# Layer 1's bf16 state copied by GpSimd instead of ScalarE, at the head of each step

## The chip, the cores and the metric

One Trainium2 chip; the kernel runs on its 8 cores, one prompt sequence and sixteen sample sequences to a core, with nothing passed between cores. The metric is the device time in microseconds (us) of the slowest core. TensorE is called PE here as in the profile, VectorE DVE, ScalarE ACT, GpSimd POOL and SyncE SP.

## The reference, cut to what matters

Two decoder layers, each with a mixer and a gated MLP. Layer 1's mixer is a gated linear recurrence with a 128x128 state for each of 8 heads. The change touches only how that state is rounded to bf16 for the matmul with the queries.

```python
def step(s, inp):                      # per chunk of tokens
    qc, kc, lfc, vc = inp
    b = jnp.cumsum(lfc, axis=1)
    q_t = qc * jnp.exp(b)
    k_t = kc * jnp.exp(-b)
    scores = jnp.where(causal, jnp.einsum('bihd,bjhd->bhij', q_t, k_t), 0.0)
    o = jnp.einsum('bhij,bjhe->bihe', scores, vc) + jnp.einsum('bihd,bhde->bihe', q_t, s)
    b_last = b[:, -1]
    s = jnp.exp(b_last)[..., None] * s + jnp.einsum('bjhd,bjhe->bhde', kc * jnp.exp(b_last[:, None] - b), vc)
    return s, o
...
o = o * lax.rsqrt(jnp.mean(o * o, axis=-1, keepdims=True) + NORM_EPS) * norm_w.astype(F32)
o = o.reshape(bsz, l, HG_WIDTH) * jax.nn.silu(g)
```

## The kernel before

The 2048 prompt tokens of a core are worked through in two segments of 1024; the first also carries 64 sample tokens, so that its 1088 columns go in three column chunks (384, 384, 320) and those of the second in two (512, 512). In each segment the stages are layer 0's mixer, its MLP, layer 1's mixer (the functions named `hg_`), its MLP and the final norm.

Layer 1's mixer takes its 8 heads in two groups of four (g = 0 and 1). A group needs 19 items of projection work: V (values), F (forget gate), Q (queries), T (transposed keys), G (output gate), in the order that `hg_items` lists. Then its recurrence runs in 16 steps of 64 tokens (`ch`), two steps to a 128-token block `p`.

The order is written out by hand for each engine and is the same in both segments. First come the items of g = 0 alone. Then, in the stretch that is called the overlap here, step j of g = 0 is paired with item j of g = 1, for j = 0 to 15, and items 16 to 18 (G1, G2, G3) follow alone. The pairs are: V0, F0, F1, V1, Q0, F2, V2, Q1, T0, F3, Q2, T1, Q3, T2, G0, T3. Last come the 16 steps of g = 1 (the tail); in segment 0 two sample units stand behind each of them. DVE, ACT and POOL take the step first and then the item, PE the item first and then the step.

What an engine does in step ch, in its order:

- DVE (`hg_step_dve`, L2315 on): the state `Shg` of four heads becomes decay times state plus the product of keys and values, in four instructions (L2328), which signal `h_st`. They wait for PE's `h_kv` of this step and for the bf16 copy of the step before (`h_s16`), as that reads what they overwrite. In even steps a mask (L2304) and, from step 4 on, the scaling by the norm of block p - 2 (L2311, `h_on`) follow.
- ACT (`hg_step_act`, L2265 on): waits for `h_st` of this step and for the matmuls of the step before, copies the four heads of `Shg` to bf16 (L2273, 128x512, `h_s16`), into `Shgb` and `odd16` by turns. In even steps the square of block p - 1 (L2262, `h_sq`) follows, in odd steps the Ln and Exp that make its norm (L2292, L2294, `h_rs`).
- PE (`hg_step_pe`, L2211 on): the output of this step (L2234, L2235, `h_o`) with the copy of the step before and, in even steps, behind `h_on` of block p - 2, which frees the bank; then the next step's keys by values (L2195, `h_kv`), and by turns scores (L2178) or the sum of squares (L2254, `h_ss`), which waits for `h_sq`.
- POOL (`hg_step_pool`, L2350 on): in even steps from 4 on, the product with the gate (L2346, `h_out`), behind `h_on`.

What an item asks: an F item is an exp for each column chunk (L2042) and three instructions over all columns (L2044, L2046, L2048) on ACT, then a scan on DVE (L2073), four or five instructions. F2 and F3 wait on ACT for DVE's keys (L2098, `h_kk`) and POOL's cast (L2146, `h_kt`) of the head two before. A Q item is two exps on ACT (L2055, L2057), a product for each chunk (L2086), L2088 and L2098 on DVE, and two small copies (L2142, L2144) and the cast L2146 on POOL. V items are copies from PSUM on ACT (L2032), G items silus (L2027). The matmuls of F, Q and G are L2015, of V L2006, T's transposes L2128. In this stretch PE has two PSUM banks for the items' chunks, by turns: a third chunk waits until the first has been read. POOL also issues the weight loads of the ring (L585), each behind the matmuls of an item that free its slot.

Of the kernel before, what the change touches and what calls it, by code (L numbers as in the profile page):

```python
# [119 lines left out]
def flat(ap):  # L120
    return ap.rearrange("p a b -> p (a b)")
# [1796 lines left out]
HH = 4  # L1918
# [241 lines left out]
def hg_state16(K, g, ch):  # L2160

    return K.Shgb[:, HH * g:HH * g + HH, :] if ch % 2 == 0 else K.L.odd16
# [94 lines left out]
def hg_sq_act(K, seg, g, p):  # L2257
    S, L = K.S, K.L
    K.act.wait_ge(S["h_o"], seg, g, 2 * p + 1)
    if p > 0 or g > 0:  # L2260
        K.act.wait_ge(S["h_ss"], seg, *((g, p - 1) if p > 0 else (0, 7)))
    K.nc.scalar.activation(out=L.sqb, in_=K.ps[hg_obank(g, p)], func=AF.Square).then_inc(S["h_sq"](seg, g, p), 1)  # L2262


def hg_step_act(K, seg, g, ch):  # L2265
    S, L = K.S, K.L
    p, half = ch // 2, ch % 2
    K.act.wait_ge(S["h_st"], seg, g, ch)
    if ch > 0:
        K.act.wait_ge(S["h_o"], seg, g, ch - 1)  # L2270
    elif g > 0:
        K.act.wait_ge(S["h_o"], seg, 0, 15)
    K.nc.scalar.copy(out=flat(hg_state16(K, g, ch + 1)), in_=flat(K.Shg[:, HH * g:HH * g + HH, :])).then_inc(S["h_s16"](seg, g, ch), 1)  # L2273
    if half == 0 and p > 0:
        hg_sq_act(K, seg, g, p - 1)
    if half == 1 and p > 0:
        hg_rstd_act(K, seg, g, p - 1)
# [7 lines left out]
def hg_rstd_act(K, seg, g, p):  # L2285
    S, L = K.S, K.L
    a = K.nc.scalar.activation
    K.act.wait_ge(S["h_ss"], seg, g, p)
    n, rstd = 8 * g + p, L.otmp[p % 2]
    if n >= 2:  # L2290
        K.act.wait_ge(S["h_out"], seg, (n - 2) // 8, (n - 2) % 8)
    a(out=rstd, in_=K.ps[7], func=AF.Ln, bias=const(K, "eps"), scale=1.0 / 128).then_inc(S["h_rl"](seg, g, p), 1)  # L2292
    K.act.wait_ge(S["h_rl"], seg, g, p)
    a(out=rstd, in_=rstd, func=AF.Exp, scale=-0.5).then_inc(S["h_rs"](seg, g, p), 1)  # L2294
# [47 lines left out]
def hg_out_pool(K, seg, g, p):  # L2342
    L = K.L
    y = L.yT[:, HH * g:HH * g + HH, p * 128:(p + 1) * 128].rearrange("p h (q i) -> p h q i", q=2)
    K.pool.wait_ge(K.S["h_on"], seg, g, p)
    K.nc.gpsimd.tensor_tensor(out=y, in0=L.otmp[p % 2].rearrange("p (q h i) -> p h q i", q=2, h=HH), in1=y, op=ALU.mult).then_inc(  # L2346
        K.S["h_out"](seg, g, p), 1)


def hg_step_pool(K, seg, g, ch):  # L2350
    p, half = ch // 2, ch % 2
    if half == 0 and p >= 2:
        hg_out_pool(K, seg, g, p - 2)

# [212 lines left out]
def hg_act(K, seg):  # L2567
    for kind, i in hg_items(seg):
        hg_proj_act(K, seg, 0, kind, i)
    for (kind, i), ch in hg_plan(seg):  # L2570
        if ch is not None:
            hg_step_act(K, seg, 0, ch)
        hg_proj_act(K, seg, 1, kind, i)
    hg_last_act(K, seg, 0)
    for ch in range(16):
        hg_step_act(K, seg, 1, ch)
        if seg == 0 and ch in (7, 15):
            hgs_last_act(K, ch // 15)
    hg_last_act(K, seg, 1)
# [33 lines left out]
def hg_pool(K, seg):  # L2613
    for kind, i in hg_items(seg):
        hg_proj_pool(K, seg, 0, kind, i)
        hg_next_pool(K, seg, 0, kind, i)
    for (kind, i), ch in hg_plan(seg):
        if ch is not None:
            hg_step_pool(K, seg, 0, ch)
        hg_proj_pool(K, seg, 1, kind, i)  # L2620
        hg_next_pool(K, seg, 1, kind, i)
    hg_last_pool(K, seg, 0)
    for ch in range(16):
        hg_step_pool(K, seg, 1, ch)
        if seg == 0 and ch in (7, 15):
            hgs_last_pool(K, ch // 15)
    hg_last_pool(K, seg, 1)
# [466 lines left out]
```

## Time and profile before

| | us |
|---|---|
| median of 3 runs (2346.98 to 2350.56) | 2349.29 |
| the profiled execution | 2350.12 |
| its span on the slowest core (core 5) | 2348.6 |
| spans of the eight cores | 2333.1 to 2348.6 |
| busy in the span: PE, DVE, ACT, POOL | 1943.4, 1196.9, 994.1, 328.5 |

Some 1.5 us of the profiled execution lie outside its span. A busy time in this profile is the union of an engine's instructions; a row of waits says how long an engine stood before an instruction and whose end released it; the chain of work that ended last leads from the last instruction back to the first. Only a wait that lies on that chain costs time. The granted clock (PEclk) is a share of full speed, 1.00 being 2.4 GHz.

### The profile page before, as it was taken

How to read it: one execution, taken by the hardware profiler on the slowest of the kernel's cores; microseconds unless marked ns; L12 is line 12 of the kernel's file. 1: busy time of each engine (PE TensorE's matmuls, PEld its weight loads, DVE VectorE, ACT ScalarE, POOL GpSimd, SP SyncE). 2: the span in 40 equal slices, each digit the busy share in tenths (PEclk: the TensorE clock that was granted, in tenths of full speed). 3: DMA queues.
4: the chain of work that ended last, by engine and by line, in shares of the span. 5: the costliest groups of instructions: out<-in, count | busy, mean ns of one | idle time of the engine just before them, and what ended most of it. 6: DMA issues, size and time to landing. Idle time of an engine off the chain costs nothing.

```text
span 2348.6 us, 33226 instructions; the slowest of 8 cores (2333.1 to 2348.6 us)
## 1 busy us (share of the span) xinstructions
PE 1943.4 (83%) x10953; PEld 1074.0 (46%) x10953; DVE 1196.9 (51%) x2424; ACT 994.1 (42%) x1879; POOL 328.5 (14%) x442
## 2 busy tenths in 40 slices
PE   2576879999998688789999586499999878699996
PEld 0243555666554346556666133234444433334442
DVE  6867446664252435446651478266633434456622
ACT  2245515664154431136651354445532554445521
POOL 4845000000010110010000005000000111110000
PEclk9877659999998775579999698599999987599998
DMA  6042365441622214425414940444425312044323
GB/s 151 19 74 93 86 145 94 73 70 32 94 46 36 36 41 131 116 58 100 73 37 79 276 81 1 86 78 76 70 38 85 69 28 36 10 85 75 64 48 99
DMA packets 118070, 175.62 MB, mean 75 GB/s; under 512 B 14720, under 2 KB 86528, under 8 KB 117120
## 3 DMA queue, kind: packets, MB, share of 16 engines
q0 software_dynamic: 27360, 105.92, 27.1%
q1 hardware_dynamic: 82096, 63.38, 9.5%
q10 hardware_dynamic: 8448, 4.20, 0.6%
q8 instruction: 93, 1.52, 0.3%
q14 instruction: 73, 0.60, 0.1%
HBM read 246.02 MB, written 32.76 MB: 119 GB/s over the span
## 4 chain that ended last, share of the span: by engine, by line
PE 62%; DVE 15%; ACT 8%; issue 6%; DMA 4%; POOL 3%; SPq 1%; DVEq 0%; ACTq 0%; POOLq 0%
PE ps L373 26%; PE ps L427 12%; PE ps L2015 4%; PE ps L277 4%; PE ps L2417 2%; DVE arena L253 2%; PE ps L884 2%; DMA xT<-xp 2%; PE ps L2006 2%; DVE Shg L2328 1%; PE ps L1384 1%; PE ps L2235 1%; PE ps L2234 1%; DVE arena L2073 1%; DVE arena L226 1%
## 5 line engine op out<-in xcount | busy, mean ns | idle before, releaser
L373 PE MATMUL ps<-arena 128*128 128x384 bf16 (+2 forms) x3520 | 632.3, 342 | 2.9 <-DVE arena L253 2.8
L373 PEld LDWEIGHTS ps<-arena 128*128 128x128 bf16 x3520 | 344.6, 98 | 290.0 <-issue 9.5
L427 PE MATMUL ps<-arena 128*128 128x384 bf16 (+2 forms) x1760 | 317.9, 343 | 4.2 <-DMA arena<-wd 4.2
L427 PEld LDWEIGHTS ps<-arena 128*128 128x128 bf16 x1760 | 172.6, 98 | 148.0 <-issue 7.0
L245 ACT ACTIVATE arena<-xT 128x384 bf16<-128x384 f32 (+2 forms) x160 | 87.8, 554 | 337.5 <-DVE xT L449 247.3
L2015 PE MATMUL ps<-arena 128*128 128x384 bf16 (+2 forms) x960 | 200.5, 370 | 32.0 <-DVE arena L2086 17.3
L514 DVE SCALAR_TENSOR_TENSOR arena<-arena,consts_sb 128x512 f32<-128x512 f32 (+2 forms) x176 | 131.9, 750 | 180.8 <-ACT arena L485 180.8
L492 ACT ACTIVATE arena<-arena 128x512 f32<-128x512 f32 (+2 forms) x176 | 112.9, 644 | 133.3 <-DVE arena L517 101.0
L449 DVE TENSOR_TENSOR xT<-xT,ps 128x384 f32<-128x384 f32 (+2 forms) x80 | 47.0, 593 | 230.4 <-PE ps L427 230.2
L475 ACT COPY arena<-ps 128x384 f32<-128x384 f32 (+2 forms) x220 | 110.3, 501 | 123.3 <-PE ps L373 121.8
L485 ACT ACTIVATE arena<-ps,consts_sb 128x384 f32<-128x384 f32 (+2 forms) x220 | 157.5, 716 | 0.0
L2015 PEld LDWEIGHTS ps<-arena 128*128 128x128 bf16 x960 | 97.8, 105 | 124.8 <-issue 58.4
L517 DVE SCALAR_TENSOR_TENSOR arena<-arena,consts_sb 128x512 f32<-128x512 f32 (+2 forms) x176 | 132.2, 751 | 19.4 <-DVE arena L514 1.4
L277 PE MATMUL ps<-arena 128*128 128x384 bf16 (+2 forms) x640 | 122.3, 354 | 16.4 <-POOL arena L2346 8.8
L313 POOL DMA_DIRECT2D arena<-wgu x88 | 46.6, 530 | 635.8 <-PE ps L373 461.1
L884 PE MATMUL ps<-arena 128*128 128x384 bf16 (+2 forms) x480 | 106.8, 370 | 28.4 <-DVE arena L226 20.0
L533 DVE TENSOR_TENSOR arena<-arena,ps 128x384 bf16<-128x384 f32 (+2 forms) x220 | 122.2, 589 | 15.2 <-ACT arena L492 14.4
L1384 PE MATMUL ps<-arena 128*128 128x512 bf16 (+1 forms) x272 | 86.6, 489 | 29.9 <-ACT arena L1494 29.6
L2328 DVE SCALAR_TENSOR_TENSOR Shg<-Shg,arena,ps 128x128 f32<-128x128 f32 x256 | 71.4, 340 | 76.3 <-PE ps L2195 71.3
L253 DVE SCALAR_TENSOR_TENSOR arena<-xT,consts_sb,arena 128x384 bf16<-128x384 f32 (+5 forms) x160 | 94.6, 652 | 29.5 <-ACT arena L204 29.5
L2234 PE MATMUL ps<-arena 64*128 64x64 bf16 x256 | 56.5, 221 | 55.3 <-DVE arena L2311 51.9
L277 PEld LDWEIGHTS ps<-arena 128*128 128x128 bf16 x640 | 64.2, 101 | 73.7 <-issue 25.5
(251 smaller groups left out, 2454.3 us busy)
## 6 DMA issues: line engine op xcount, KB each, us to landing
arena<-wgu POOLq DMA_DIRECT2D x88, 512.0 KB, 6.1
arena<-wd POOLq DMA_DIRECT2D x32, 704.0 KB, 7.8
arena<-wc POOLq DMA_DIRECT2D x32, 512.0 KB, 7.0
arena<-wab POOLq DMA_DIRECT2D x20, 512.0 KB, 12.2
arena<-wo POOLq DMA_DIRECT2D x16, 512.0 KB, 6.2
arena<-hg SPq DMA_DIRECT2D x32, 256.0 KB, 3.1
hg_s<-arena SPq DMA_DIRECT2D x32, 256.0 KB, 2.5
arena<-ret SPq DMA_DIRECT2D x16, 256.0 KB, 4.5
```

Of the source, the lines that this page charges most:

```text
L253: K.nc.vector.scalar_tensor_tensor(out=K.L.hT[:, k, c0:c0 + n], in0=K.xT[:, k, c0:c0 + n], scalar=K.consts[:, nwo + k:nwo + k + 1], in1=K. ...
L277: ins = K.nc.tensor.matmul(K.ps[out_bank(m)][:, 0:n], lhsT=w[:, mo % 2, k, :], rhs=yT[:, k, c0:c0 + n], start=k == 0, stop=k == KT - 1)
L373: ins = nc.tensor.matmul(K.ps[3 * u + ci][:, 0:n], lhsT=w[:, u, k, :], rhs=L.hT[:, k, c0:c0 + n], start=k == 0, stop=k == KT - 1)
L427: ins = K.nc.tensor.matmul(K.ps[b][:, 0:n], lhsT=w[:, f, :], rhs=L.actT[:, f, c0:c0 + n], start=f == 0, stop=f == FT - 1)
L475: nc.scalar.copy(out=gb[:, 2 + c0:2 + c0 + n1], in_=K.ps[ci][:, 0:n1]).then_inc(S["f_copy"](seg, layer, f, ci), 1)
L485: nc.scalar.activation(out=cb[:, c0:c0 + n], in_=K.ps[ci][:, 0:n], func=AF.Identity, bias=K.consts[:, cbo + f:cbo + f + 1], scale=K.consts ...
L492: nc.scalar.activation(out=sb[:, a:a + m], in_=cb[:, a:a + m], func=AF.Silu).then_inc(S["f_silu"](seg, layer, f, pi), 1)
L514: v.scalar_tensor_tensor(out=cb[:, a:a + n], in0=gb[:, 1 + a:1 + a + n], scalar=w1, in1=cb[:, a:a + n], op0=ALU.mult, op1=ALU.add).then_in ...
L517: ins = v.scalar_tensor_tensor(out=cb[:, a:a + n], in0=gb[:, a:a + n], scalar=w0, in1=cb[:, a:a + n], op0=ALU.mult, op1=ALU.add)
L533: v.tensor_tensor(out=L.actT[:, f, c0:c0 + n], in0=sb[:, c0:c0 + n], in1=K.ps[3 + ci][:, 0:n], op=ALU.mult).then_inc(S["f_act"](seg, layer ...
L884: ins = K.nc.tensor.matmul(K.ps[ab_bank(j, ci)][:, 0:n], lhsT=w[:, j % 2, k, :], rhs=L.hT[:, k, c0:c0 + n], start=k == 0, stop=k == KT - 1)
L2015: ins = K.nc.tensor.matmul(K.ps[bank][:, 0:n], lhsT=w[:, i % 2, k, :], rhs=L.hT[:, k, c0:c0 + n], start=k == 0, stop=k == KT - 1)
```

## The change

The ScalarE copy of the state, with the waits ahead of it, is taken out of `hg_step_act`; the same copy with the same waits stands at the head of `hg_step_pool`, on GpSimd. The signal `h_s16` and all who wait for it stay. In POOL's order the copy of step j stands ahead of that step's gate product and of item j's copies, cast and weight load; in ACT's order the square or norm of step j and the instructions of item j no longer stand behind `h_st` of step j.

```diff
 def hg_step_act(K, seg, g, ch):
     S, L = K.S, K.L
     p, half = ch // 2, ch % 2
-    K.act.wait_ge(S["h_st"], seg, g, ch)
-    if ch > 0:
-        K.act.wait_ge(S["h_o"], seg, g, ch - 1)
-    elif g > 0:
-        K.act.wait_ge(S["h_o"], seg, 0, 15)
-    K.nc.scalar.copy(out=flat(hg_state16(K, g, ch + 1)), in_=flat(K.Shg[:, HH * g:HH * g + HH, :])).then_inc(S["h_s16"](seg, g, ch), 1)
     if half == 0 and p > 0:
         hg_sq_act(K, seg, g, p - 1)
     if half == 1 and p > 0:
...
 def hg_step_pool(K, seg, g, ch):
+    S = K.S
     p, half = ch // 2, ch % 2
+    K.pool.wait_ge(S["h_st"], seg, g, ch)
+    if ch > 0:
+        K.pool.wait_ge(S["h_o"], seg, g, ch - 1)
+    elif g > 0:
+        K.pool.wait_ge(S["h_o"], seg, 0, 15)
+    K.nc.gpsimd.tensor_copy(out=flat(hg_state16(K, g, ch + 1)), in_=flat(K.Shg[:, HH * g:HH * g + HH, :])).then_inc(S["h_s16"](seg, g, ch), 1)
     if half == 0 and p >= 2:
         hg_out_pool(K, seg, g, p - 2)
```

## Rows read from the trace of the kernel before

**Rows 1.** Stretches on core 5: us, busy of each engine (instructions), PEclk, DMA share, GB/s.
```profile
716.00:866.00 150.00, 113.53 (x658) 60.98 (x656) 55.84 (x135) 65.14 (x94) 19.26 (x27) 0.78 0.16 29
866.00:1018.00 152.00, 112.61 (x675) 91.00 (x673) 71.20 (x245) 30.04 (x52) 11.69 (x11) 0.52 0.41 111
...
1880.00:1997.00 117.00, 91.14 (x493) 43.44 (x491) 49.80 (x108) 60.19 (x82) 17.88 (x22) 0.84 0.18 32
1997.00:2058.00 61.00, 37.56 (x265) 21.84 (x265) 26.82 (x81) 26.29 (x43) 9.92 (x9) 0.51 0.03 10
```

**Rows 2.** Waits, 716 to 866: engine, line, releaser: total, times, longest.
```profile
ACT Shgb L2273 <- DVE Shg L2328: 36.0, 8, 8.6
DVE arena L2073 <- ACT arena L2048: 35.5, 4, 9.4
...
ACT arena L2273 <- DVE Shg L2328: 22.4, 6, 7.4
```

**Rows 3.** Waits, 1880 to 1997.
```profile
DVE arena L2073 <- ACT arena L2048: 28.2, 4, 8.6
```

**Rows 4.** ACT in order of time, step 2 and F1, segment 0: start, us, instruction.
```profile
737.92 0.62 ACT L2273 CAST arena<-Shg 128x512 bf16<-128x512 f32 x1 [3.88 <-DVE Shg L2328]
...
741.95 0.44 ACT L2042 ACTIVATE arena<-ps 128x320 f32<-128x320 f32 x1 [2.15 <-PE ps L2015]
742.48 1.20 ACT L2044 ACTIVATE arena<-arena,consts_sb 128x1088 f32<-128x1088 f32 x1
```

**Rows 5.** DVE in order of time, behind F1, segment 0.
```profile
746.37 2.62 DVE L2073 TENSOR_TENSOR_SCAN arena<-arena 128x256 f32<-128x256 bf16 x5 [8.26 <-ACT arena L2048]
748.90 1.09 DVE L2328 SCALAR_TENSOR_TENSOR Shg<-Shg,arena,ps 128x128 f32<-128x128 f32 x4
```

**Rows 6.** PE in order of time: third chunks of F0 and F1, third tile of V1.
```profile
728.37 1.25 PE L2015 MATMUL ps<-arena 128*128 128x320 bf16 x8 [1.30 <-ACT arena L2042]
...
739.56 2.29 PE L2015 MATMUL ps<-arena 128*128 128x320 bf16 x8 [5.58 <-ACT arena L2042]
...
752.69 3.47 PE L2006 MATMUL ps<-arena 128*128 128x512 bf16 x8 [2.52 <-ACT arena L2032]
```

**Rows 7.** DVE, state updates of steps 4, 6, 8 and 15 of the overlap, segment 0.
```profile
757.73 1.12 DVE L2328 SCALAR_TENSOR_TENSOR Shg<-Shg,arena,ps 128x128 f32<-128x128 f32 x4 [7.73 <-PE ps L2195]
...
780.48 1.09 DVE L2328 SCALAR_TENSOR_TENSOR Shg<-Shg,arena,ps 128x128 f32<-128x128 f32 x4
...
798.47 1.10 DVE L2328 SCALAR_TENSOR_TENSOR Shg<-Shg,arena,ps 128x128 f32<-128x128 f32 x4
...
850.27 1.12 DVE L2328 SCALAR_TENSOR_TENSOR Shg<-Shg,arena,ps 128x128 f32<-128x128 f32 x4 [6.61 <-PE ps L2195]
```

**Rows 8.** DVE, state updates of steps 3, 4 and 15 of the overlap, segment 1.
```profile
1899.46 1.10 DVE L2328 SCALAR_TENSOR_TENSOR Shg<-Shg,arena,ps 128x128 f32<-128x128 f32 x4
1908.16 1.12 DVE L2328 SCALAR_TENSOR_TENSOR Shg<-Shg,arena,ps 128x128 f32<-128x128 f32 x4 [7.60 <-PE ps L2195]
...
1980.20 1.12 DVE L2328 SCALAR_TENSOR_TENSOR Shg<-Shg,arena,ps 128x128 f32<-128x128 f32 x4 [1.88 <-PE ps L2195]
```

**Rows 9.** PE's sum of squares in the first tail, step 2.
```profile
891.66 0.58 PE L2254 MATMUL ps<-arena,onesb 128*128 128x512 bf16 x1 [2.15 <-ACT arena L2262]
```

**Rows 10.** POOL's groups of lines L2142, L2146 and L2346: durations in ns, min/median/max.
```profile
L2142 POOL COPY arena<-arena x16: 201/202/496, 665.9 to 1969.7; 128x16 f32<-128x16 f32 x16
...
L2146 POOL CAST arena<-arena x16: 1040/1093/2148, 668.8 to 1972.2; 128x1088 bf16<-128x1088 f32 x8, 128x1024 bf16<-128x1024 f32 x8
...
L2346 POOL TENSOR_TENSOR arena<-arena x32: 1142/1151/1172, 760.0 to 2057.3; 128x512 bf16<-128x512 f32 x32
```

**Rows 11.** Line L2273 of ACT: who waited for it (us, times).
```profile
  DVE Shg L2328: 5.0, 6
```

**Rows 12.** DVE, two state updates of the second tail, in order of time.
```profile
2016.09 1.12 DVE L2328 SCALAR_TENSOR_TENSOR Shg<-Shg,arena,ps 128x128 f32<-128x128 f32 x4 [2.38 <-PE ps L2195]
2018.51 1.12 DVE L2328 SCALAR_TENSOR_TENSOR Shg<-Shg,arena,ps 128x128 f32<-128x128 f32 x4 [1.29 <-PE ps L2195]
```

## The prediction, made before the changed kernel was run

> **What bounds the kernel now.** I read four views in this order: the stretches, the waits, then each engine's instructions in order of time, and last who waits for the copy. The copy exists only in layer 1's recurrence, so only four stretches can move [rows 1]: the overlap of each segment (150.0 us in segment 0, 117.0 in segment 1) and the tail of each (152.0 and 61.0). In both overlaps no engine is full. PE has most to do, 113.5 of 150.0 and 91.1 of 117.0 us, the latter at granted clocks of 0.78 and 0.84, so part of this busy time is itself matmuls at the 1.2 GHz level. ACT and DVE are busy under half of segment 0's overlap and about half of segment 1's.
>
> The waits say why [rows 2]. ACT stands 36.0 + 22.4 = 58.4 us before its copies until DVE has updated the state, and DVE stands 35.5 us before the scans of four F items until ACT's last instruction of the item; in segment 1 that second wait is 28.2 us [rows 3]. The two feed each other. DVE's order is update j, item j, update j+1; ACT's is copy j (behind update j), item j. An F item thus runs in turns: ACT's item, DVE's scan, DVE's next update, ACT's copy, and only then ACT's next item. In segment 0, ACT stood 3.88 us before the copy of step 2, which is the scan and the update, and F1's first long instruction began at 742.48 [rows 4]; F1's scan then started at 746.37, after a wait of 8.26 us, and the update of step 3 at 748.90 [rows 5]. The same 3.88 us stands four times in this stretch. It is on the path: during it DVE does the work ahead of ACT, then ACT that ahead of DVE. PE joins in because its third chunk needs a bank that the item's first instruction on ACT frees: it waited 5.58 us before the third chunk of F1 and 2.52 us before the third tile of V1 [rows 6].
>
> **The change, part by part.** Removed from ACT: 64 copies of 0.62 us [rows 4], 16 in each of the four stretches, and their waits. What ACT does behind them doesn't need this step's update: the square needs the output of the step before, the norm the sum of squares, the item PE's chunks. Added on POOL: 64 copies. No row has this instruction there, but two of its kind bracket it: a one-input f32 copy of 16 elements takes 0.201 us and the cast of 1024 elements 1.040 at its fastest [rows 10]. A line through both gives 0.20 + 496 x 0.000832 = 0.61 us for 512, the same as ACT. The upper bound is the 512-element product of two inputs, 1.151 us [rows 10]. I take 0.61, since it is the same kind of instruction, and no gain below ACT's 0.62.
>
> **Segment 0's overlap.** I followed the order of each engine forward with the durations of the trace; how far the state updates move ahead is this:
> - To step 4. The load of the function table for F0 no longer stands behind the copy, 0.7 us, as F0's chunks come from PE hardly earlier. F1: the wait of 3.88 and the copy's place of about 0.5 go, and the third chunk follows a short gap instead of one of 5.58 us, so that it should take 1.25 rather than 2.29 us [rows 4, 6]: 5.4. V1's casts stood behind such a wait too: 3.88 + 0.5, and its third tile should take about 1.7 at the full clock instead of 3.47 [rows 4, 6]: 6.1. Together 12.2; update 4 goes from 757.73 [rows 7] to about 745.5.
> - To step 6. Q0's exps are ready before DVE wants them (1.1 us); F2 no longer stands behind update 5, its copy and the norm (about 3.0), and its third chunk is quick (1.0): 5.1, in sum 17.3. Update 6 goes from 780.48 to about 763 [rows 7].
> - To step 8. V2's third tile waits less for ACT (about 2.5) and Q1's exps a little (1.0): 3.5, in sum 21. Update 8 from 798.47 to about 777.5 [rows 7]. F3 adds nothing: its exps follow PE's chunks.
> - To step 15. Q2 and Q3 each lose 1.4 us in which DVE waited for the exps. G0's third chunk, which waited for ACT behind two copies, two norm instructions, a square and a table load, comes some 4.5 us sooner. In sum 28.3; update 15 from 850.27 to about 822 [rows 7]. G1 to G3 run at PE's pace, before and after.
> I take 27.5, as I rounded waits in the change's favour.
>
> **Segment 1's overlap.** Two chunks fit the two banks, so PE is held up less. F0 0.4 and F1 4.2: update 3 from 1899.46 to about 1895. V1's third tile stood 5.2 us behind ACT and ran at the low clock: 5.9, update 4 from 1908.16 to about 1897.5. F2 and Q0 give 1.4, Q2 and Q3 only 0.5, as there PE's transposes and chunks bind before ACT's exps. In sum 12.4, update 15 from 1980.20 to about 1968 [rows 8]. I take 12.
>
> **The tails.** The first: its sample units on PE and DVE hold the path. In step 2 PE waited 2.15 us for the square, which stood behind the copy [rows 9]: 2 us gained. The second: two steps of 64 tokens take 6.87 us, over PE's output at the low clock, its keys by values, and DVE's update, mask and norm. The copy lies beside this: between the end of one update, 2016.09 + 1.12 = 2017.21, and the start of the next, 2018.51, there are 1.30 us [rows 12]; a POOL copy needs 0.15 to start, 0.61 and 0.15 to release, 0.91. So 0. That cover ends at a copy of 1.00 us; at 1.151 it costs 0.15 for each of 7 pairs, 1 us. DVE waited for the copy only six times, 5.0 us in all [rows 11], where two updates follow each other directly; as long as POOL's copy equals ACT's they stay as they are.
>
> **What POOL's queue now holds back.** Behind each copy's wait for the update stand the gate product, which waits for a later DVE instruction anyway; Q's two small copies and cast, which come after the item's work on DVE; and the ring's weight loads. F1's load moves some 3 us later, but its slot is read from Q2 on, eight items later; the others alike. Ahead of copy j+1 stands item j's cast at worst. In Q items it takes up to 2.148 us [rows 10] from L2098's start and ends just before the next update does: no delay.
>
> **A rule that speaks against it.** The cast of L2146 took 1.040 us at the least and 2.148 at the most [rows 10]: the long ones started just after a DVE product of two SBUF inputs, the short ones ended before it. The Trainium skill, "SBUF — State Buffer", section "Who interferes with whom", says that such a DVE instruction and a GpSimd instruction that reads SBUF exclude each other, in the order of issue; by that rule, the trace agrees. Behind an update DVE next runs instructions with a PSUM input or a scan that is still waiting for ACT, so I expect the lock to be met rarely. What it would cost if it were met always is the second rival.
>
> **The sum.** 27.5 + 12 + 2 + 0 = 41.5 us. The profiled execution: 2350.1 - 41.5 = 2308.6. It stands 0.8 above the median of 2349.3, so the median comes to 2307.8; I say 2308. The bounds within this case: if PE's chunks stay at the low clock wherever I took the full one (six places in segment 0 and one in segment 1, 1.0 to 1.7 each), 9 us less, 2317; if PE also keeps the full clock in Q1, F3 and Q3, about 1.4 us each in both segments, 8 more, 2300.
>
> **The rivals.**
> - The gain stops after the first turns. For it: PE is busy 76% and 78% of the overlaps [rows 1], and each wait of a scan also contains ACT's own 4 us. If only F1 and V1 gain, 12.2 + 10 + 2 = 24 us, 2325. Against it: F2 and G0 stood behind copies too. Chance 0.12.
> - The lock is met at every copy: 2.148 - 1.040 = 1.1 us more [rows 10]. At the four places in the overlaps where updates follow directly that is 4.4; in the second tail 0.91 + 1.1 - 1.30 = 0.7 for each of 7 pairs, 5. Time 2318. Against it: the DVE order above. Chance 0.10.
> - The wait only changes hands, for DVE then waits for the same ACT work, bound by PE's chunks. Then only the tail's 2 us are left: 2347. For it: the scans wait for ACT, not for the copy. Against it: the 3.88 us in which ACT had F1's chunks ready and stood. Chance 0.08.
> - Slower: DVE's next update stands behind POOL's copy. If the copy takes 2.1 us in effect (the long cast), it is 1.5 more than ACT's; six places [rows 11] cost 9, the tail 0.15 + 2.1 + 0.15 - 1.30 = 1.1 for each of 7 pairs 8, and one output in the first tail 1.5. That is 18.5: it makes the kernel slower only where the overlaps give less than about 18. With nothing from them, 2349 + 18.5 - 2 = 2366. Chance 0.06.
>
> **How the numbers follow.** My case has 0.64, the others 0.12, 0.10, 0.08 and 0.06. The predicted time is my case's, 2308. The range of 2298 to 2332 holds nearly all of my case, the lock and the partial gain. A measurement here tells about 0.2%, 4.7 us, from no change. Faster by more: 0.64 + 0.12 + 0.10 = 0.86; within it: 0.08; slower: 0.06.
>
> **What would show it.** The copy as a POOL cast of about 0.61 us; the first overlap near 122 us and the second near 105, with the clock a little higher; ACT's waits of 58.4 us gone, F1's scan about 4 us after the start of update 2 rather than 10; PE's waits for L2042 small; the second tail still 61. I am wrong if the copy takes over 1 us, if DVE waits much more than 5.0 us for it, or if the scans wait for ACT as long as before. Then the turns were set by ACT's item and PE's chunks, not by the copy's place.

## The result, and the profile after

The changed kernel takes 2298.07 us (median of 4 runs), the kernel before 2348.22 beside it. The ratio of the two is 0.9776, 95% interval 0.9761 to 0.9791, that is 52.6 us or 2.2% less. I had forecast 41.5. Applied to the 2349.3 from which the sum was made, the ratio gives 2296.7, just outside my range, whose lower end was 2298. One run in which the cores of one die were slower, at a lower granted clock (2494.81), is left out of the ratio.

Below, core 5 is compared with core 5, as the cores' spans differ by more than 10 us for reasons outside the recurrence. First the stretches of the kernel after, now cut at state updates: from the first update of the overlap to the first of the tail, and from there to the last of the tail, for segment 0 and then segment 1 (us, then the busy time of PE, of its weight loads, of DVE, ACT and POOL with the number of instructions, then PEclk, DMA share, GB/s).

```profile
711.30:836.70 125.40, 103.49 (x660) 58.10 (x660) 56.34 (x138) 59.78 (x82) 28.73 (x44) 0.87 0.24 44
836.70:968.00 131.30, 106.50 (x637) 86.97 (x637) 66.06 (x232) 14.59 (x24) 17.77 (x23) 0.50 0.42 113
1837.30:1950.10 112.80, 92.69 (x552) 45.96 (x552) 52.18 (x118) 56.45 (x73) 28.93 (x40) 0.90 0.22 38
1950.10:1999.00 48.90, 35.42 (x248) 20.92 (x248) 24.22 (x78) 12.04 (x20) 17.13 (x22) 0.50 0.00 1
```

Cut in the same way, the first and third were 155.4 and 129.6 us before, at granted clocks of 0.79 and 0.84. The overlaps are 30 and 17 us shorter, and the same 660 and 552 matmuls keep PE busy for 103.5 and 92.7 us, where it was 114.4 and 99.9. So the same matmuls took 10.9 and 7.2 us less, at a higher granted clock. How much of this lay on the path, beside the stalls that went, no run below separates, as none changes the clock alone.

The waits of the first overlap, for [rows 2] (engine, line, releaser: total, times, longest). L2352 is the copy on POOL; DVE's update is now L2322.

```profile
POOL arena L2352 <- DVE Shg L2322: 34.7, 8, 10.9
...
DVE arena L2073 <- ACT arena L2048: 25.2, 4, 9.0
POOL Shgb L2352 <- DVE Shg L2322: 24.9, 8, 6.9
...
PE ps L2015 <- ACT arena L2042: 2.6, 3, 1.1
```

The wait of some 60 us for the update is still there, but it stands on POOL, which has nothing urgent behind it. DVE's wait for ACT fell from 35.5 to 25.2 us, and PE's before the chunks of F items (L2015 behind L2042) from 10.5 to 2.6.

ACT and DVE in order of time around F1 and V1, for [rows 4] and [rows 5]:

```profile
730.59 1.20 ACT L2044 ACTIVATE arena<-arena,consts_sb 128x1088 f32<-128x1088 f32 x1
...
733.18 1.20 ACT L2048 ACTIVATE arena<-arena,consts_sb 128x1088 f32<-128x1088 f32 x1
734.29 0.67 ACT L2286 ACTIVATE arena<-ps,consts_sb 128x512 f32<-128x512 f32 x1
735.05 0.63 ACT L2288 ACTIVATE arena<-arena 128x512 f32<-128x512 f32 x1
735.59 1.06 ACT L2032 CAST arena<-ps 128x512 bf16<-128x512 f32 x2
```

```profile
730.34 1.10 DVE L2322 SCALAR_TENSOR_TENSOR Shg<-Shg,arena,ps 128x128 f32<-128x128 f32 x4
...
734.48 2.62 DVE L2073 TENSOR_TENSOR_SCAN arena<-arena 128x256 f32<-128x256 bf16 x5 [2.71 <-ACT arena L2048]
737.02 1.10 DVE L2322 SCALAR_TENSOR_TENSOR Shg<-Shg,arena,ps 128x128 f32<-128x128 f32 x4
739.76 1.12 DVE L2322 SCALAR_TENSOR_TENSOR Shg<-Shg,arena,ps 128x128 f32<-128x128 f32 x4 [1.64 <-PE ps L2195]
```

F1's first long instruction on ACT starts 0.25 us after update 2 starts, where it had started 5.8 us after it. The scan waits 2.71 us instead of 8.26, and ACT goes on to the norm and V1's casts while the scan runs. PE's third chunks, for [rows 6]:

```profile
728.71 1.25 PE L2015 MATMUL ps<-arena 128*128 128x320 bf16 x8 [1.08 <-ACT arena L2042]
...
736.30 1.89 PE L2006 MATMUL ps<-arena 128*128 128x512 bf16 x8 [1.17 <-ACT arena L2032]
```

F1's chunk took 1.25 us, as assumed, V1's tile 1.89 (I had 1.7).

The copy itself, on POOL (duration min/median/max in ns), with who waited for it, for [rows 11]; this is core 3, the slowest of the profiled run:

```profile
L2352 POOL CAST arena<-Shg x32: 607/613/614, 713.8 to 1996.6; 128x512 bf16<-128x512 f32 x32
L2352 POOL CAST Shgb<-Shg x32: 607/610/615, 721.4 to 2000.8; 128x512 bf16<-128x512 f32 x32
...
  PE ps L2234: 6.6, 3
  DVE Shg L2322: 5.2, 6
```

All 64 took 0.607 to 0.615 us, against a forecast of 0.61. DVE waited for it six times, 5.2 us in all, as it had waited for ACT's copy six times, 5.0 us. PE stood before its output for POOL's copy in three places, 6.6 us in all; for ACT's copy it had stood once, 3.3 us.

How far the updates moved ahead on core 5, each counted from the first update of its overlap:

| to the start of | forecast, us | measured, us |
|---|---|---|
| segment 0: update 4 | 12.2 | 12.3 |
| update 6 | 17.3 | 17.6 |
| update 8 | 21 | 20.6 |
| update 15 | 28.3 (27.5 taken) | 28.7 |
| first update of the tail | the same | 30.0 |
| segment 1: update 3 | 4.6 | 4.5 |
| update 4 | 10.5 | 10.3 |
| update 15 | 12.4 (12 taken) | 13.9 |
| first update of the tail | the same | 16.8 |

The next table has the same stretches as means over the eight cores, read from the start times of the 64 updates of each core. "To 15" runs from update 0 to update 15 of g = 0, "G" from there to the first update of g = 1, "tail" from there to its last update. "Seg." is segment.

| kernel | seg. 0: to 15 | G | tail | seg. 1: to 15 | G | tail | sum |
|---|---|---|---|---|---|---|---|
| before | 132.5 | 21.8 | 132.4 | 108.9 | 20.9 | 48.8 | 465.4 |
| after | 104.1 | 20.1 | 130.2 | 95.0 | 18.4 | 47.8 | 415.6 |

The sum is 49.8 us less, and the medians differ by 50.2. The ratio says 52.6, but its interval runs from 49 to 56 us.

The table stops at the last update, and the change goes on working behind it. There ACT had the norm of block 6 behind the copy of step 15, and DVE's last two scalings waited for ACT (core 5, DVE, before and then after):

```profile
2050.23 1.12 DVE L2328 SCALAR_TENSOR_TENSOR Shg<-Shg,arena,ps 128x128 f32<-128x128 f32 x4 [2.34 <-PE ps L2195]
2053.52 0.75 DVE L2311 SCALAR_TENSOR_TENSOR arena<-ps,consts_sb,arena 128x512 f32<-128x512 f32 x1 [2.17 <-ACT arena L2294]
2056.40 0.75 DVE L2311 SCALAR_TENSOR_TENSOR arena<-ps,consts_sb,arena 128x512 f32<-128x512 f32 x1 [2.13 <-ACT arena L2294]
```

```profile
1997.88 1.12 DVE L2322 SCALAR_TENSOR_TENSOR Shg<-Shg,arena,ps 128x128 f32<-128x128 f32 x4 [2.34 <-PE ps L2195]
1999.91 0.75 DVE L2305 SCALAR_TENSOR_TENSOR arena<-ps,consts_sb,arena 128x512 f32<-128x512 f32 x1 [0.91 <-ACT arena L2288]
2002.80 0.75 DVE L2305 SCALAR_TENSOR_TENSOR arena<-ps,consts_sb,arena 128x512 f32<-128x512 f32 x1 [2.13 <-ACT arena L2288]
```

From the last update of segment 1 to the last scaling it is 6.18 us before and 4.91 after, as means over the cores, so a further 1.3 us are gained. Runs 3, 5 and 7 below, which leave the copies of segment 1's tail on ACT, have 6.18 again, and run 10, the changed kernel once more, has 4.91. With it the change's work is 51.1 us. In segment 0 this place gains nothing (10.43 and 10.45 us).

### The profile page after: what moved, and what is told of

It is laid out like the page before. It is cut to its first block, busy times and chain, and to the rows that moved or that the text cites. A ratio compares the mean times of both kernels' runs of the same rounds, so it can differ in the third digit from the quotient of the medians.

```text
span 2296.1 us, 33256 instructions; the slowest of 8 cores (2284.0 to 2296.1 us)
## 1 busy us (share of the span) xinstructions
PE 1922.1 (84%) x10953; PEld 1067.0 (46%) x10953; DVE 1196.1 (52%) x2424; ACT 958.8 (42%) x1815; POOL 368.5 (16%) x506
## 4 chain that ended last, share of the span: by engine, by line
PE 65%; DVE 14%; ACT 6%; issue 6%; DMA 4%; POOL 3%; SPq 0%; DVEq 0%; ACTq 0%; POOLq 0%
PE ps L373 27%; PE ps L427 12%; PE ps L2015 6%; PE ps L277 4%; PE ps L2418 2%; DVE arena L253 2%; PE ps L884 2%; PE ps L2006 2%; PE ps L2235 2%; PE ps L2234 1%; PE ps L1384 1%; DMA arena<-wd 1%; PE ps L2195 1%; DVE arena L226 1%; DVE arena L926 1%
## 5 line engine op out<-in xcount | busy, mean ns | idle before, releaser
L2015 PE MATMUL ps<-arena 128*128 128x384 bf16 (+2 forms) x960 | 196.4, 365 | 14.7 <-DVE arena L2086 10.5
L2015 PEld LDWEIGHTS ps<-arena 128*128 128x128 bf16 x960 | 96.9, 103 | 105.2 <-issue 39.7
L533 DVE TENSOR_TENSOR arena<-arena,ps 128x384 bf16<-128x384 f32 (+2 forms) x220 | 122.1, 588 | 15.4 <-ACT arena L492 15.0
L2322 DVE SCALAR_TENSOR_TENSOR Shg<-Shg,arena,ps 128x128 f32<-128x128 f32 x256 | 71.4, 340 | 56.7 <-PE ps L2195 51.5
```

The costliest lines, as they stand in the source:

```text
L533: v.tensor_tensor(out=L.actT[:, f, c0:c0 + n], in0=sb[:, c0:c0 + n], in1=K.ps[3 + ci][:, 0:n], op=ALU.mult).then_inc(S["f_act"](seg, layer ...
L2015: ins = K.nc.tensor.matmul(K.ps[bank][:, 0:n], lhsT=w[:, i % 2, k, :], rhs=L.hT[:, k, c0:c0 + n], start=k == 0, stop=k == KT - 1)
```

## The experiments

In the experiments "the kernel before" was run again beside each group of runs, and each ratio is to it; the interval of a ratio reaches 2 to 7 us to either side in runs 1 to 8, and 12 to 14 in runs 9 and 10, so that smaller differences are read from the stretches. In runs 5 to 7 the copies on ACT signal through a semaphore of their own.

Two theories were to be told apart first. **Order**: the gain is that ACT no longer stands behind this step's update before it works on the item. **Load**: the gain is the 64 x 0.62 = 40 us of work that ACT no longer has; that this is close to the forecast makes it a serious rival. The table of stretches for all runs stands behind the last one.

**1. The waits stay on ACT, the copy goes.**

```diff
 def hg_step_act(K, seg, g, ch):
     S, L = K.S, K.L
     p, half = ch // 2, ch % 2
+    K.act.wait_ge(S["h_st"], seg, g, ch)
+    if ch > 0:
+        K.act.wait_ge(S["h_o"], seg, g, ch - 1)
+    elif g > 0:
+        K.act.wait_ge(S["h_o"], seg, 0, 15)
```

> The changed kernel, with ACT's two waits (for this step's state update and for the output of the step before) put back at their old place, but no copy behind them; the copy stays on POOL. The order theory says that the gain came from ACT no longer standing behind the update: with the waits back only the copy's own place of 0.5 us is saved in each turn between ACT and DVE, some 8 turns in each overlap, so 2338 to 2343 us, overlap of segment 0 within 6 us of before and DVE's waits for L2048 near 33 us. The load theory says that it came from the 64 x 0.62 = 40 us of work that ACT lost: then this kernel keeps it and runs at 2298 to 2301.

Measured: ratio 0.9947 (0.9927 to 0.9966), 12 us less than before, a little under the expected range; the stretches give 11.1. ACT's instructions behind the wait took over its place (core 5, waits and order of time, 716 to 866 and 726 to 746):

```profile
DVE arena L2073 <- ACT arena L2048: 33.7, 4, 9.1
ACT arena L2291 <- DVE Shg L2327: 31.9, 6, 8.7
```

```profile
729.27 0.60 ACT L2262 ACTIVATE arena<-ps 128x512 bf16<-128x512 f32 x1 [3.89 <-DVE Shg L2327]
```

The 3.88 us of [rows 4] are back, before the square instead of the copy. Taking the work away while the wait stays gives a fifth of the gain.

**2. The load stays on ACT, the waits go.**

```diff
 def hg_step_act(K, seg, g, ch):
     S, L = K.S, K.L
     p, half = ch // 2, ch % 2
+    if ch + g > 0:
+        K.act.wait_ge(S["h_f"], seg, *((g, ch - 1) if ch > 0 else (0, 15)), "spare")
+    K.nc.scalar.copy(out=flat(K.Sretb), in_=flat(K.Sret)).then_inc(S["h_f"](seg, g, ch, "spare"), 1)
```

> The changed kernel, with a spare ScalarE copy of the same size and types (retention state onto its own bf16 image, which holds the same values) at the old copy's place in all 64 steps, behind nothing but the spare copy before it. ACT has its old load again and none of its waits for the update. Order theory: each spare copy lengthens only those turns in which ACT is late, 0.5 us in some 4 to 6 places of each overlap, so 2302 to 2305. Load theory: the 40 us come back, 2335 to 2340.

Measured: ratio 0.9795 (0.9774 to 0.9815), 48 us less than before; by the stretches 46.3, that is 3.5 us more than the changed kernel takes, 3.2 of it in segment 1's overlap. So ACT's old load costs some 3.5 us in all. The load theory falls.

**3. The copy stays on ACT, behind the item.** POOL does nothing new.

```diff
     for (kind, i), ch in hg_plan(seg):
         if ch is not None:
             hg_step_act(K, seg, 0, ch)
         hg_proj_act(K, seg, 1, kind, i)
+        if ch is not None:
+            hg_copy_act(K, seg, 0, ch)
     hg_last_act(K, seg, 0)
     for ch in range(16):
+        hg_copy_act(K, seg, 1, ch)
         hg_step_act(K, seg, 1, ch)
```

(`hg_copy_act` is the copy with its waits, taken out of `hg_step_act`.)

> The kernel before, with the copy still on ACT, but in the overlap behind item j's instructions instead of ahead of them; in the tails as before. POOL does nothing new. Order theory: ACT works on item j during DVE's turn, and the copy follows when the update is long done, so nearly the whole gain of the overlaps comes (some 40 us of the 46), each next item being 0.5 us later; the tails gain nothing (3 us less than the changed kernel). 2304 to 2312. Load theory, or a theory by which POOL as the free engine matters: 2345 to 2350, nothing gained.

Measured: ratio 0.9831 (0.9803 to 0.9860), 40 us less than before; by the stretches 41.7. The tails are those of the kernel before to 0.1 us, the overlaps 1.8 and 2.8 us behind the changed kernel's. ACT alone, in another order (core 5):

```profile
725.77 1.20 ACT L2048 ACTIVATE arena<-arena,consts_sb 128x1088 f32<-128x1088 f32 x1
726.88 0.60 ACT L2281 CAST Shgb<-Shg 128x512 bf16<-128x512 f32 x1
727.38 0.58 ACT L2262 ACTIVATE arena<-ps 128x512 bf16<-128x512 f32 x1
727.87 0.85 ACT L2042 ACTIVATE arena<-ps 128x384 f32<-128x384 f32 x2
```

No wait stands before the copy, since the update was over when the item was done. So five sixths of the gain is the order, and doesn't need POOL.

**4. The copy twice on POOL.** A spare copy ahead of each copy makes the bf16 state some 0.6 us late in all 64 steps.

```diff
+    if ch + g > 0:
+        K.pool.wait_ge(S["h_ebl"], seg, *((g, ch - 1) if ch > 0 else (0, 15)), "spare")
+    K.nc.gpsimd.tensor_copy(out=flat(K.Sretb), in_=flat(K.Sret)).then_inc(S["h_ebl"](seg, g, ch, "spare"), 1)
     K.nc.gpsimd.tensor_copy(out=flat(hg_state16(K, g, ch + 1)), in_=flat(K.Shg[:, HH * g:HH * g + HH, :])).then_inc(S["h_s16"](seg, g, ch), 1)
```

> The changed kernel, with a spare POOL copy of the same size ahead of each state copy, so that the bf16 state comes 0.61 us later in all 64 steps. If the cover is as I read it (1.30 us between two updates in the second tail, and only six places where an update waits for the copy), it costs 7 x 0.22 = 1.5 in the tail, 6 x 0.61 = 3.7 at the six places and 0.6 to 1 at outputs: 2303 to 2306. If the copy is on the path in every step: 64 x 0.61 = 39 us, 2337.

Measured: ratio 0.9818 (0.9798 to 0.9837), some 10 us over the changed kernel; by the stretches 6.2, 2.5 of it in the second tail, 1.6 in the G stretch ahead of it and none in the first tail. In the second tail two steps take 7.11 us where they took 6.87, close to the 0.22 us by which 0.15 + 1.22 + 0.15 exceeds the cover of 1.30 [rows 12]. Six such pairs make 1.4 us; the other 1.1 come at two early steps, where updates follow each other directly (core 5, DVE):

```profile
1985.10 1.12 DVE L2322 SCALAR_TENSOR_TENSOR Shg<-Shg,arena,ps 128x128 f32<-128x128 f32 x4 [1.52 <-POOL Shgb L2355]
...
1992.21 1.12 DVE L2322 SCALAR_TENSOR_TENSOR Shg<-Shg,arena,ps 128x128 f32<-128x128 f32 x4 [1.52 <-POOL Shgb L2355]
```

A copy on the path in every step would have cost 39 us. The slower rival had the place right, but its price was not due with a copy of 0.61 us.

**5. The tails' copies back on ACT.** The kernel takes POOL's copy `if g == 0` and ACT's, with its old waits, `if g == 1`.

> POOL copies in the overlaps only (g = 0); in the tails (g = 1) the copy and its waits are back on ACT. By the stretches of the changed kernel the tails gave 2.2 and 0.9 us, so this one keeps 46.5 of the 49.7 us: ratio to before 0.9790 to 0.9805, some 3 us above the changed kernel. If the tails carried a larger share that other stretches hid, as a load theory has it (32 of the 64 copies are there), half of the gain would be gone: ratio 0.988.

Measured: ratio 0.9801 (0.9786 to 0.9815); by the stretches 3.4 us over the changed kernel, 3.2 of it in the two tails. The 32 copies of the tails are worth 3 us, and 1.3 behind the last update; the 32 of the overlaps are worth 46.

**6 and 7. Steps 14 and 15, back on ACT and alone on POOL.** Run 6 takes POOL's copy `if g == 1 or ch < 14`, run 7 `if g == 0 and ch >= 14`; ACT has the others, with its old waits.

> The changed kernel with steps 14 and 15 of g = 0 back on ACT, copy and waits, in both segments (2 of 32 steps of the overlaps). Theory of the term that I missed: in the kernel before, G0's third chunk and T3 waited for ACT, PE's clock fell, and G1's chunks ran at 0.50. With ACT standing before updates 14 and 15 again, G0's third chunk is late again (some 4 us in segment 0), and the stretch from update 15 to the tail goes back from 20.1 to about 21.5 and from 18.4 to about 20.5, with G1's first chunks at a granted clock of 0.50: 7 to 9 us above the changed kernel, ratio 0.981 to 0.982. If only the place of the copies matters and not the clock, it costs 4 x 0.6 = 2.4 us: ratio 0.9787.

> The kernel before with only steps 14 and 15 of g = 0 on POOL, in both segments: the complement of the run before this one within the overlaps. If the two gains are separate and add up, it is 7 to 9 us below the kernel before (ratio 0.9960 to 0.9970), with G1 at full clock. If the late part only comes because all of the overlap is denser, it is within 3 us of before (ratio 0.9987 to 1.0).

Measured: run 6 has 0.9824 (0.9807 to 0.9840), by the stretches 8.7 us over the changed kernel. The G stretches are 21.8 and 20.9 us long, as before the change; with two of 16 steps back on ACT, all that they had gained is gone. PE's clock shows part of it. In run 6, G1 of segment 1 starts in the first of these windows (core 5):

```profile
1939.00:1941.00 2.00, 2.00 (x11) 0.98 (x11) 0.55 (x1) 1.97 (x3) 0.00 (x0) 0.67 0.00 0
1941.00:1943.00 2.00, 2.00 (x6) 0.66 (x5) 0.75 (x1) 0.88 (x2) 0.00 (x0) 0.50 0.00 0
```

Its 16 matmuls took 5.30 us there. In the changed kernel they took 3.62, in a window at the full clock:

```profile
1939.65 5.30 PE L2015 MATMUL ps<-arena 128*128 128x512 bf16 x16
```

```profile
1933.16 3.62 PE L2015 MATMUL ps<-arena 128*128 128x512 bf16 x16
1933.00:1937.00 4.00, 3.78 (x19) 1.58 (x18) 1.14 (x2) 3.41 (x6) 0.59 (x1) 1.00 0.00 0
```

In the kernel before, the 48 matmuls of G1 to G3 ran in one piece from 1982.41 on, at first at 0.50:

```profile
1982.41 13.35 PE L2015 MATMUL ps<-arena 128*128 128x512 bf16 x48
1982.00:1988.00 6.00, 6.00 (x18) 2.28 (x18) 0.85 (x2) 4.56 (x6) 0.00 (x0) 0.50 0.00 0
```

Shortly before, PE had stood 2.05 us for a scaling on DVE and 0.35 for G0's first silu, ahead of which ACT had two copies, the two instructions of a norm, a square and a table load. Of the 2.4 us by which the G stretches of segment 1 differ between run 6 and the changed kernel, 1.7 are thus the 1.2 GHz level. The granted clock over whole G stretches, as means over the cores, says the same: PE stood at that level for 8.2 and 8.3 us in segment 0 and 1 before, for 2.3 and 2.6 in the changed kernel, and for 8.2 and 5.0 in run 6.

Run 7 has 0.9994 (0.9985 to 1.0004), no difference that can be told; the stretches say 2.9 us. Taken out of the full change these two steps cost 8.7 us; put alone into the kernel before they bring 3. The parts don't add up: as long as the earlier steps hold DVE and PE, a free ACT at the end finds little to do earlier. G1 of segment 1 still ran in part at the low clock (5.07 us for its 16 matmuls). So the copies of steps 14 and 15 are needed for the gain of the G stretches, but don't bring it alone.

**8. A version that beats both.** DVE's order is altered on top of the change. The scaling that frees PE's bank is moved ahead of the even steps' update, and that of block 7 of g = 0 behind step 0 of g = 1.

```diff
 def hg_step_dve(K, seg, g, ch):
...
         for i in range(HH):
             K.dve.wait_ge(S["h_ebl"], seg, g, i)
+    if half == 0 and p >= 2:
+        hg_on_dve(K, seg, g, p - 2)
     K.dve.wait_ge(S["h_kv"], seg, g, ch)
...
-    if half == 0 and p >= 2:
-        hg_on_dve(K, seg, g, p - 2)
...
-    hg_last_dve(K, seg, 0)
+    hg_on_dve(K, seg, 0, 6)
     for ch in range(16):
         hg_step_dve(K, seg, 1, ch)
+        if ch == 0:
+            hg_on_dve(K, seg, 0, 7)
```

> A version meant to beat both: the changed kernel with DVE's order altered. The scaling by the norm of block p - 2 (which frees the PSUM bank for which PE waits) stands at the head of even steps, ahead of that step's state update, and that of block 7 of g = 0 stands behind step 0 of g = 1. In the second tail the loop of 6.87 us for two steps then loses update, mask and scaling from PE's path: some 4.9 us, 7 x 2 = 13 us less. In the first tail PE waited 19 us for the scaling, perhaps 10 of them on the path. Before each tail some 2.5 us. The overlaps little. 2298 - 28 = 2270, ratio 0.963 to 0.972. If the sample units and the copy hold the tails anyway, only the 5 us before the tails come: ratio 0.9755.

Measured: 2266.49 us, ratio 0.9639 (0.9625 to 0.9653), 85 us less than the kernel before; the stretches give 82, and 32 less than the changed kernel. The time is near the expected one partly by luck: the second tail gave 7.8 us where I had 13, the overlaps 3.8 and 6.0 where I had little. Two steps of the second tail take 5.12 us (core 5):

```profile
1952.40 0.75 DVE L2305 SCALAR_TENSOR_TENSOR arena<-ps,consts_sb,arena 128x512 f32<-128x512 f32 x1 [0.91 <-ACT arena L2288]
1953.07 1.11 DVE L2324 SCALAR_TENSOR_TENSOR Shg<-Shg,arena,ps 128x128 f32<-128x128 f32 x4
...
1957.52 0.75 DVE L2305 SCALAR_TENSOR_TENSOR arena<-ps,consts_sb,arena 128x512 f32<-128x512 f32 x1 [0.91 <-ACT arena L2288]
1958.19 1.11 DVE L2324 SCALAR_TENSOR_TENSOR Shg<-Shg,arena,ps 128x128 f32<-128x128 f32 x4
```

**9. The same order of DVE on the kernel before**, with the copy still on ACT.

> DVE's new order of the run before (scaling by the norm at the head of even steps, that of block 7 behind step 0 of g = 1) on the kernel before, the copy still on ACT with its waits. If the two changes are separate and add up, it lies as far below the kernel before as the last version lay below the changed kernel: 0.9639 / 0.9776 = 0.986, some 2317 us. If the scaling at the head needs the norm that ACT makes behind its copy, the tails' loop of two steps is longer than the 5.12 us of the last version by the copy's 0.62 and its wait: 0.990 to 0.993.

Measured: ratio 0.9988, with a wide interval (0.9936 to 1.0040) that holds no change; the stretches are 3.3 us shorter in sum. The same edit that is worth 32 us on the changed kernel is worth 3 here. Both parts of my expectation were off: the tails gain 5.6 and 3.1 us and the G stretches 3.1 and 0.9, but the overlaps lose 7.4 and 2.0. The norm for block p - 2 stands on ACT behind the copy of the odd step, which waits for that step's update; DVE now needs it ahead of the next update and stands for it (core 5, second tail):

```profile
2022.30 0.75 DVE L2311 SCALAR_TENSOR_TENSOR arena<-ps,consts_sb,arena 128x512 f32<-128x512 f32 x1 [2.17 <-ACT arena L2294]
```

**10. The changed kernel again.**

> The changed kernel once more, on the chip of the experiments and with more rounds: 0.976 to 0.979 of the kernel before, the bf16 copies on POOL 0.61 us each, the six stretches from the first state update of the overlap to the last of the tail 49 to 51 us shorter in sum. Outside them nothing is changed, so whatever the ratio shows beyond 50 us (0.9787) is from run to run.

Measured: ratio 0.9823, outside what I expected, but with an interval of 0.9765 to 0.9881, as its runs scattered between 2297 and 2324 us; this settles nothing. The stretches repeat to 0.4 us in sum and to 0.7 one by one, which is the least that a difference between two rows of the table must exceed.

| kernel | seg. 0: to 15 | G | tail | seg. 1: to 15 | G | tail | sum |
|---|---|---|---|---|---|---|---|
| 1 waits kept | 126.7 | 21.5 | 132.0 | 106.7 | 19.3 | 48.1 | 454.3 |
| 2 load kept | 104.1 | 20.3 | 130.2 | 98.2 | 18.4 | 47.8 | 419.1 |
| 3 copy behind item | 105.8 | 20.3 | 132.5 | 97.8 | 18.5 | 48.8 | 423.6 |
| 4 POOL copy twice | 104.6 | 20.5 | 130.2 | 96.0 | 20.0 | 50.4 | 421.7 |
| 5 tails on ACT | 103.7 | 20.1 | 132.7 | 95.6 | 18.4 | 48.5 | 419.0 |
| 6 steps 14, 15 on ACT | 107.7 | 21.8 | 130.3 | 95.8 | 20.9 | 47.8 | 424.2 |
| 7 only steps 14, 15 | 131.4 | 21.6 | 132.1 | 108.5 | 20.0 | 48.8 | 462.4 |
| 8 scaling first | 100.2 | 16.8 | 122.1 | 89.0 | 15.3 | 40.0 | 383.4 |
| 9 the same, copy on ACT | 139.8 | 18.7 | 126.9 | 111.0 | 20.1 | 45.7 | 462.1 |
| 10 changed, again | 103.3 | 20.0 | 130.3 | 95.3 | 18.4 | 47.8 | 415.2 |

## Why the prediction was right and wrong

**What bounds the kernel: right.** The turns between ACT and DVE were the path, and the wait before the copy was what closed them. Run 1 puts the wait back and loses four fifths of the gain; runs 2 and 3 keep the work on ACT without the wait and keep nearly all of it.

**The copy's price and its cover: right.** 0.61 us by the line through two POOL rows, 0.607 to 0.615 measured. By my sum the second tail covers a copy up to 1.00 us; run 4 went past it and paid 0.24 us for each pair of steps, where the sum says 0.22. There are six such pairs, not the seven that I counted.

**Segment 0's overlap: right** to 0.4 us at all four updates (at the last 28.7 for 28.3, and 28.4 over all cores). Taking 27.5 instead, "as I rounded waits in the change's favour", had no ground in a row and cost 0.9.

**The step that failed: "G1 to G3 run at PE's pace, before and after".** I ended both sums at update 15 and gave the stretch behind it nothing. It gained 1.8 and 2.5 us, 4.3 in all. PE's pace was not the same in both: in segment 1 much of G1 ran at the 1.2 GHz level before and all of it at the full clock after (the windows under runs 6 and 7). In segment 0 PE had stood 4.15 us for ACT ahead of G0's third chunk, and stands 0.71 after (core 5):

```profile
845.94 2.29 PE L2015 MATMUL ps<-arena 128*128 128x320 bf16 x8 [4.15 <-ACT arena L2027]
```

```profile
812.89 1.25 PE L2015 MATMUL ps<-arena 128*128 128x320 bf16 x8 [0.71 <-ACT arena L2027]
```

The changed kernel itself shows what the level is worth there: three of its cores stood at 1.2 GHz for 5.3 to 5.5 us of segment 0's G stretch and took 20.8 to 21.0 us for it, the other five for at most 1.1 us and took 19.5 to 19.7. Run 6 shows that the term goes when the copies of steps 14 and 15 go back. That the shorter stalls ahead of G1 are what kept the clock up is how the traces look, not something that a run tests alone. I had put the clock on the third chunks one by one, but not on the work behind the last of them.

**Segment 1's overlap: too small.** 12.4 by the working and 12 taken, 13.9 measured. Updates 3 and 4 fit; the 1.5 us came in small steps between updates 4 and 11, where I had held PE's chunks to bind first. I have not tested which.

**The tails: 2 us for the first, right (2.2). 0 for the second, 0.9 measured, and 1.3 behind its last update.** At its start too PE had waited for a square behind a copy (0.82 us, and not at all after); I had looked for that only in the first. At its end the norm of block 6 stood behind the last copy; I had ended the sum at the updates.

**The sum.** 41.5 forecast, 51.1 in the traces. Of the 9.6 between them 4.3 are from the G stretches, 2.0 and 0.9 from the overlaps of segments 1 and 0, 0.9 and 0.2 from the tails of segments 1 and 0, and 1.3 from behind the last update. The bound that I gave for more gain, 8 us for a full clock in Q1, F3 and Q3, was of about that size but for another place, so that it was luck that the time came out as near the range as it did. The error is one-sided: each place where I let something bind "as before" was dropped from the sum, and in a chain that gets denser such places give too.

**The rivals.** The partial gain, the change of hands and the slower case did not come. The lock of GpSimd and DVE never held a copy: none took longer than 0.616 us on any core. DVE's masks and scalings, which have a PSUM input, were not slowed beside a copy either (0.409 to 0.419 and 0.734 to 0.747 us, alone 0.415 to 0.425 and 0.743 to 0.751, core 5). But on every core one DVE instruction of a sample unit, which started 0.06 us after a copy had started, took 0.70 us instead of 0.34 (core 5):

```profile
854.72 0.70 DVE L2467 TENSOR_SCALAR arena<-arena,consts_sb 64x512 bf16<-64x512 bf16 x1
875.25 0.34 DVE L2467 TENSOR_SCALAR arena<-arena,consts_sb 64x512 bf16<-64x512 bf16 x1
```

So beside a copy the lock was met to a visible effect once on each core, and DVE paid for it. That fits the rule of the Trainium skill ("SBUF — State Buffer", "Who interferes with whom"), by which whichever engine issues first keeps the shared ports and the other waits. The kernel before shows this order too, which my reading of [rows 10] missed: of the 12 casts L2146 on core 5 that took 1.04 to 1.09 us, ten had a DVE product start beside them before they ended, and eight of these products took 1.39 to 1.47 us instead of some 1.22. What a met lock would cost this copy, no run here shows.

## What to carry to other kernels

On an engine that works in order, look at what stands behind a wait, not at how long the instruction is: a 0.62 us copy whose operand comes late held back work that was ready, and moving it behind that work on the same engine gave five sixths of what moving it to an idle engine gave. When a chain is made denser, follow the sum to the end of the stretch, with PE's clock: the matmuls behind a removed stall ran faster here too. And parts of such a change don't add up. Two steps were worth 3 us alone and 9 within the whole, and one reordering 3 us without the change and 32 with it.

## What the runs showed that I had not expected

ACT could take back all 64 copies' worth of work for 3.5 us (run 2), though it is busy for about half of the overlaps. And DVE's order was worth two thirds of the change itself once ACT was free: where an engine's instruction frees a bank, its place within the step can matter more than its length, here 6.87 against 5.12 us for two steps in the second tail.
